# The end of a hybrid attention and state-space block: one root per tile, another order of additions, scalings and stores, and small work on GpSimd

**Profiler page.** One profiled execution on the slowest core, in us unless ns is written; L12 is line 12 of the kernel. 1 busy time (PEld: TensorE's weight loads), 2 busy tenths in 40 slices (PEclk: granted clock), 3 DMA queues, 4 the chain that ended last, 5 costly groups with the idle time before them and its releaser, 6 DMA issues.

```text
span 420.0 us, 7286 instructions
## 1 busy us (share of the span) xinstructions
PE 403.4 (96%) x2660; PEld 330.4 (79%) x2660; DVE 318.8 (76%) x712; ACT 209.5 (50%) x404; POOL 119.9 (29%) x158
## 2 busy tenths in 40 slices
PE   5899999999999999999999999999999999999992
PEld 4688888889778886777787778888888888887882
DVE  2779999899989999998998911172294387689995
ACT  6743497831455369887766632222222222356524
POOL 0364443265349830426251267300000000000000
PEclk9999999999999999999999999999999999999997
DMA  8996991833752147300110115986633333331005
GB/s 286 145 250 180 159 284 43 236 80 101 210 141 51 53 88 179 86 1 2 51 48 6 50 51 163 364 224 200 201 100 101 101 83 90 103 126 51 0 0 201
DMA packets 72835, 51.36 MB, mean 122 GB/s; under 512 B 20945, under 2 KB 65633, under 8 KB 72801
## 3 DMA queue, kind: packets, MB, share of 16 engines
q1 hardware_dynamic: 72496, 50.57, 45.6%
q10 hardware_dynamic: 304, 0.33, 0.2%
HBM read 46.37 MB, written 4.19 MB: 120 GB/s over the span
## 4 chain that ended last, share of the span: by engine, by line
PE 55%; DVE 31%; SPq 5%; ACT 3%; issue 3%; DMA 1%; DVEq 0%
PE bank L1214 16%; PE bank L1216 15%; PE bank L1215 15%; DVE bank L1640 6%; DVE X L1640 5%; PE bank L1497 3%; PE bank L1518 3%; PE bank L1479 2%; DVE prob L1987 2%; SPq L636 1%; DVE s5p L1640 1%; ACT prob L1079 1%; DVE pwt L1640 1%; DVE prob L2010 1%; DMA d_on_diagonal<-in_s_d 1%
## 5 line engine op out<-in xcount | busy, mean ns | idle before, releaser
L1214 PE MATMUL bank<-hT_lo,w_hi 128*128 128x512 f32 x288 | 114.8, 399 | 1.3 <-DVE hT_lo L1680 1.1
L1216 PE MATMUL bank<-hT_hi,w_hi 128*128 128x512 f32 x288 | 112.3, 390 | 0.0
L1215 PE MATMUL bank<-hT_hi,w_lo 128*128 128x512 f32 x288 | 112.2, 390 | 0.0
L819 POOL TENSOR_TENSOR w_lo<-raw,w_hi 128x256 fp32r<-128x256 f32 (+2 forms) x120 | 85.2, 741 | 83.1 <-ACT w_hi L868 72.4
L868 ACT ACTIVATE w_hi<-raw 128x1024 fp32r<-128x1024 f32 (+2 forms) x49 | 51.0, 1041 | 46.4 <-PE bank L1216 45.8
L1214 PEld LDWEIGHTS bank<-hT_lo,w_hi 128*128 128x128 f32 x288 | 54.1, 188 | 14.8 <-issue 3.0
L1216 PEld LDWEIGHTS bank<-hT_hi,w_hi 128*128 128x128 f32 x288 | 54.1, 188 | 11.6
L1215 PEld LDWEIGHTS bank<-hT_hi,w_lo 128*128 128x128 f32 x288 | 54.1, 188 | 10.5
L1079 ACT ACTIVATE prob<-prob,nmax 128x128 f32<-128x128 f32 (+2 forms) x64 | 35.1, 551 | 9.3 <-DVE nmax L1987 9.3
L1141 ACT ACTIVATE tmp<-bank 128x512 f32<-128x512 f32 x16 | 9.6, 598 | 59.0 <-PE bank L1216 56.5
L2089 DVE TENSOR_TENSOR w_lo<-raw,w_hi 128x1024 fp32r<-128x1024 f32 x18 | 22.0, 1225 | 13.9 <-ACT w_hi L868 13.8
(11 more groups left out here) (306 smaller groups left out, 792.0 us busy)
## 6 DMA issues: line engine op xcount, KB each, us to landing
raw<-in_w_in SPq DMA_DIRECT2D x28, 512.0 KB, 4.1
raw<-in_w_in SPq DMA_DIRECT2D x16, 256.0 KB, 4.0
b<-in_w_out SPq DMA_DIRECT2D x4, 1024.0 KB, 7.6
raw<-in_w_out SPq DMA_DIRECT2D x6, 512.0 KB, 3.8
x_sb<-in_x SPq DMA_DIRECT2D x4, 512.0 KB, 5.2
raw<-in_w_proj_s SPq DMA_DIRECT2D x4, 512.0 KB, 3.4
raw<-in_w_proj_nsa SPq DMA_DIRECT2D x8, 256.0 KB, 4.1
r_sb<-in_x SPq DMA_DIRECT2D x1, 2048.0 KB, 8.5
```

The lines of the kernel that those rows point to most:

```text
L819: ins = nc.gpsimd.tensor_tensor(lo[:, ks, cs], whole[:, ks, cs], hi[:, ks, cs].bitcast(F32), ALU.subtract)
L1214: nc.tensor.matmul(dst, w[0], x[1], start=first, stop=False, skip_group_check=True)
L1215: nc.tensor.matmul(dst, w[1], x[0], start=False, stop=False, skip_group_check=True)
L1216: return nc.tensor.matmul(dst, w[0], x[0], start=False, stop=last, skip_group_check=True)
```

**Timings so far.**

- time, median of 3: 421.72 us (421.6 to 421.86)
- profiled execution, its own time: 421.85 us
- its span, first to last instruction: 420.0 us
- TensorE busy: 403.4 us (96%)
- VectorE busy: 318.8 us (76%)
- ScalarE busy: 209.5 us (50%)
- GpSimd busy: 119.9 us (29%)
- mean granted TensorE clock: 0.994

**Computes.**

```python
    x = x + merged @ w_out[l]
    return rmsnorm(x, final_g)

def rmsnorm(x, g):
    xf = x.astype(jnp.float32)
    y = xf * lax.rsqrt(jnp.mean(xf * xf, axis=-1, keepdims=True) + RMS_EPS)
    return (y * g.astype(jnp.float32)).astype(x.dtype)
```

**Modification.**

- The low parts of the last product's two weight pieces (12 and 13) and of the four left sums `s4` are computed on GpSimd instead of VectorE; the last product's have a semaphore of their own. ScalarE makes the high parts of `s4` ahead of pieces 11 and 12.
- Tiles 2 and 3 get a root each (`tile_root`), and GpSimd makes the small sums: mean so far plus epsilon, and minus half of the mean.
- VectorE scales a tile's high half right behind its inverse; tile 0's high half ahead of tile 1's inverse.
- The stores go out in the order 2 low, 2 high, 3 low, 3 high, 0 high, 0 low, 1 high (SyncE), 1 low (ScalarE), instead of 2 low, 2 high, 3 low, 3 high, 1 high, 0 low, 0 high, and 1 low.

```diff
         def wait_piece_low(eng, p):
-            eng.wait_ge(piece_low, p + 1)
+            if PRODUCTS[p // 2] == "P3":
+                eng.wait_ge(last_low, p % 2 + 1)
+            else:
+                eng.wait_ge(piece_low, p + 1)
...
# SyncE
-            for i in (2, 3, 1, 0):
-                if i != 1:
-                    sp.wait_ge(y_ready[i], 1)
-                    sp.dma_start(out[0, P * i:P * i + P, 0:512], r_sb[:, i, 0:512]).then_inc(stored, 16)
-                sp.wait_ge(y_high_ready[i], 1)
-                sp.dma_start(out[0, P * i:P * i + P, 512:1024], r_sb[:, i, 512:1024]).then_inc(stored, 16)
+            for i, h in ((2, 0), (2, 1), (3, 0), (3, 1), (0, 1), (0, 0), (1, 1)):
+                sp.wait_ge((y_ready, y_high_ready)[h][i], 1)
+                sp.dma_start(out[0, P * i:P * i + P, 512 * h:512 * h + 512], r_sb[:, i, 512 * h:512 * h + 512]).then_inc(stored, 16)
...
# GpSimd
+            for k in range(4):
+                pl.wait_ge(s4_high, k + 1)
+                nc.gpsimd.tensor_tensor(s4_lo[:, k, :], merged_whole[4 + k][:, 0:256], s4_hi[:, k, :].bitcast(F32),
+                                        ALU.subtract).then_inc(s4_split, 1)
+            for p in (12, 13):
+                (hi, lo), whole = piece_parts(p), piece_whole(p)
+                pl.wait_ge(piece_high, p + 1)
+                nc.gpsimd.tensor_tensor(lo, whole, hi.bitcast(F32), ALU.subtract).then_inc(last_low, 1)
+            def minus_half_mean(i, n, squares):
+                pl.wait_ge(fin_sq, squares)
+                nc.gpsimd.tensor_scalar(rms[:, 1, i:i + 1], ssq4[:, i, n:n + 1], -0.5 / D, fin_part[:, 1, i:i + 1],
+                                        ALU.mult, ALU.add).then_inc(half_done, 1)
+            pl.wait_ge(fin_sq, 4)
+            nc.gpsimd.tensor_scalar(fin_part[:, 0, :], ssq4[:, :, 0], 1.0 / D, EPS, ALU.mult, ALU.add).then_inc(part_done, 1)
+            nc.gpsimd.tensor_scalar(fin_part[:, 1, :], ssq4[:, :, 0], -0.5 / D, -0.5 * EPS, ALU.mult, ALU.add).then_inc(minus_part_done, 1)
+            pl.wait_ge(minus_part_done, 1)
+            minus_half_mean(2, 1, 5)
+            minus_half_mean(3, 1, 6)
+            minus_half_mean(0, 1, 7)
+            pl.wait_ge(fin_sq, 8)
+            nc.gpsimd.tensor_scalar(fin_part[:, 0, 1:2], ssq4[:, 1, 1:2], 1.0 / D, fin_part[:, 0, 1:2], ALU.mult, ALU.add).then_inc(part_done, 1)
+            nc.gpsimd.tensor_scalar(fin_part[:, 1, 1:2], ssq4[:, 1, 1:2], -0.5 / D, fin_part[:, 1, 1:2], ALU.mult, ALU.add).then_inc(minus_part_done, 1)
+            pl.wait_ge(minus_part_done, 2)
+            minus_half_mean(1, 2, 9)
...
# ScalarE
-            for p in range(7, 13):
+            for p in range(7, 11):
                 high_part(p)
             for k in range(4):
                 ac.wait_ge(s4_made, k + 1)
                 nc.scalar.activation(s4_hi[:, k, :], merged_whole[4 + k][:, 0:256], ACT.Copy).then_inc(s4_high, 1)
+            for p in (11, 12):
+                high_part(p)
...
+            def tile_root(i, n, count, parts):
+                ac.wait_ge(fin_sq, count)
+                ac.wait_ge(part_done, parts)
+                nc.scalar.activation(rms[:, 2, i:i + 1], ssq4[:, i, n:n + 1], ACT.Sqrt, scale=1.0 / D, bias=fin_part[:, 0, i:i + 1])\
+                    .then_inc(fin_sqrt, 1)
+            ac.wait_ge(rg_done, 2)
             for t in range(2):
                 wait_read(ac, f"P5_{t}", 1)
                 square(2 + t, high, 1)
-            ac.wait_ge(part_done, 2)
-            nc.scalar.activation(rms[:, 2, 2:4], rms[:, 0, 2:4], ACT.Sqrt).then_inc(fin_sqrt, 1)
-            ac.wait_ge(rg_done, 2)
-            scale_low(2, 1)
+                tile_root(2 + t, 1, 5 + t, 1)
+                scale_low(2 + t, t + 1)
             wait_drained(ac, "P3_0")
             square(0, high, 1)
-            last_root(0, 1, 7)
+            tile_root(0, 1, 7, 1)
             wait_drained(ac, "P3_1a")
             square(1, slice(512, 768), 1)
-            scale_low(3, 1)
             wait_drained(ac, "P3_1b")
             square(1, slice(768, 1024), 2)
-            ac.wait_ge(part_done, 3)
-            last_root(1, 2, 9)
-            scale_low(0, 2)
-            scale_low(1, 3)
+            tile_root(1, 2, 9, 2)
+            scale_low(0, 3)
+            scale_low(1, 4)
...
# VectorE
-            def inverse(k, i, n, squares):
-                ve.wait_ge(fin_sq, squares)
-                ts(rms[:, 1, i:i + 1], ssq4[:, i, n:n + 1], -0.5 / D, fin_part[:, 1, i:i + 1], MUL, ADD)
-                inverse_root(fin_sqrt, k + 1, i, i + 1, root_done, k + 1)
-                return rms[:, 3, i:i + 1]
+            def inverse(k, i):
+                root, inv, t = (rms[:, n, i:i + 1] for n in (2, 3, 4))
+                ve.wait_ge(fin_sqrt, k + 1)
+                link(V.reciprocal(inv, root))
+                ve.wait_ge(half_done, k + 1)
+                stt(t, inv, rms[:, 1, i:i + 1], inv, MUL, MUL)
+                V.scalar_tensor_tensor(out=inv, in0=t, scalar=1.5, in1=inv, op0=ADD, op1=MUL).then_inc(root_done, 1)
+                ve.wait_ge(root_done, k + 1)
+                return inv
...
-            for k in range(4):
-                ve.wait_ge(s4_high, k + 1)
-                V.tensor_tensor(s4_lo[:, k, :], merged_whole[4 + k][:, 0:256], s4_hi[:, k, :].bitcast(F32), SUB).then_inc(s4_split, 1)
...
-            low_part(12)
             for t in range(2):
                 add_product(f"P4_{t}", 2 + t, low, [(f"P6_{t}", 1)])
-            low_part(13)
             ve.wait_ge(fin_sq, 4)
-            mean_so_far(slice(0, NT), ssq4[:, :, 0])
+            times_gain(slice(2, 4), low)
             add_product("P5_0", 2, high, [("P6_0", 2)])
-            times_gain(slice(2, 4), low)
+            inv = inverse(0, 2)
+            scaled_by_gain(2, high, inv, y_high_ready[2])
             add_product("P5_1", 3, high, [("P6_1", 2)])
             add_product("P5_1", 1, high, [("P6_1", 3)])
...
+            inv_3 = inverse(1, 3)
             add_product("P3_0", 0, high, [("P6_0", 3)])
-            scaled_by_gain(2, high, rms[:, 3, 2:3], y_high_ready[2])
+            scaled_by_gain(3, high, inv_3, y_high_ready[3])
             add_product("P3_1a", 1, slice(512, 768), [("P5_1", 2)])
-            scaled_by_gain(3, high, rms[:, 3, 3:4], y_high_ready[3])
+            inv_0 = inverse(2, 0)
             add_product("P3_1b", 1, slice(768, 1024), [("P5_1", 2)])
...
-            inv_0 = inverse(1, 0, 1, 7)
-            inv = inverse(2, 1, 2, 9)
+            scaled_by_gain(0, high, inv_0, y_high_ready[0])
+            inv = inverse(3, 1)
             scaled_by_gain(1, high, inv, y_high_ready[1])
-            scaled_by_gain(0, high, inv_0, y_high_ready[0])
```

More of the change, by code:

```diff
@@ L424, in build_program @@
         b_blocks_in = [sem(f"w_out_{n}_in") for n in ("11", "21", "12", "22")]
-        piece_high, piece_low, low_on_vector, t_made, s_split, s4_made, s4_high, s4_split = (sem(n) for n in (
+        piece_high, piece_low, low_on_vector, t_made, s_split, s4_made, s4_high, s4_split, last_low, half_done, minus_part_done = (sem(n) for n in (
             "piece_high_done", "piece_low_done", "w_low_on_vector", "w_out_combination_made", "merged_combination_split",
-            "s4_made", "s4_high_done", "s4_split"))
+            "s4_made", "s4_high_done", "s4_split", "last_product_low", "minus_half_mean_done", "minus_half_part_done"))
         w1_in, compressed = [sem("w1_even_in"), sem("w1_odd_in")], sem("compressed")
@@ L1174, in _, with scale_low @@
                 square(2 + t, low, 0)
+            def scale_low(i, roots):
+                ac.wait_ge(root_done, roots)
+                nc.scalar.activation(r_sb[:, i, low], r_sb[:, i, low], ACT.Copy, scale=rms[:, 3, i:i + 1]).then_inc(y_ready[i], 1)
+            def tile_root(i, n, count, parts):
[4 more added lines that the diff above has]
+            ac.wait_ge(rg_done, 2)
             for t in range(2):
```

**Predicted.** TensorE sets the pace until its last matmul at 412.25 us, the chain behind it the end. Output traffic ending 1.5 us earlier, less 0.2 for GpSimd's small sums, gave 420.4 us, range 419.9 to 421.3.

**Effect.** The kernel now needs 0.51% more time.

| | before | after |
|---|---|---|
| time, median | 421.7 us (421.53 to 421.94, 6 runs) | 423.78 us (423.62 to 424.01, 6 runs) |
| ratio to before, 95% interval | | 1.0051 (1.0041 to 1.0061) |
| profiled execution: its time, its span | 421.85 us, 420.0 us | 424.01 us, 421.8 us |

What follows compares the result with a forecast made beforehand.

Steps and rivals of the forecast that it cites:

- moving the low parts to GpSimd takes nothing off TensorE's path and only empties VectorE earlier: Up to the last matmul at 412.25 us: TensorE sets the pace, so the moved low parts only free VectorE sooner.
- TensorE does not wait: In the last 20 us of the kernel before, no wait of TensorE shows; its last matmul ends at 412.25 us.
- addition, square and root of the last half stay where they are: Behind the last matmul: addition 412.29, square 412.74, root 413.35 to 413.64 us, the same after the change.
- reciprocal and two small operations take 0.7: After the last root at 413.64 us: they take about 0.7, so tile 1's scaling runs from 414.35 to 415.05.
- only two stores remain behind the last scaling, 1.5 us less: Behind 415.1 us: two of 256 KB remain, traffic ends near 417.4 to 417.6 instead of 419.1, 1.5 us less.
- The 0.2 us for GpSimd's small sums: Allowance of 0.2 us taken off the gain for the small sums on GpSimd, which no row priced.
- The way to the other side: GpSimd answers late or slows VectorE; last addition slips 1 to 2 us, time 422.6 us; slower: chance 0.06.

**Why the prediction was wrong.**

The main cause of the 2.1 us: GpSimd's subtractions and VectorE's operations that read two operands from SBUF did not run side by side. Where they met, VectorE stood still until GpSimd had finished, and its gain multiplication of tiles 0 and 1 took 3.41 us instead of 1.22. With those subtractions cut to 16 columns the changed kernel took 420.2 us, with them put back on VectorE 421.54, and with one of them started some 1.7 us later, beside additions from PSUM, 421.44, against 423.78 as changed and 421.7 before.

The Trainium skill, page "SBUF — State Buffer", sections "Who interferes with whom" and "Summary: rules for kernel authors", says that a VectorE instruction with two SBUF inputs contends with a GpSimd instruction that reads SBUF, and that the second one to issue fully blocks until the first has finished. The trace agrees: the held operations end 1.08 us after GpSimd's, and the additions with one operand in PSUM keep their 0.6 us.

About 0.4 of the 2.1 us stays open. It lies outside the span: the time is 2.2 us longer than the span, instead of 1.8. That does not go with the standstills: it is 2.2 with the subtractions cut too, and 1.8 when the subtractions alone are moved, which brings the same standstills. It is also 1.8 with the subtractions back on VectorE and with one of them started later, so 0.4 us of what these two win lies there.

The steps, one by one:

- That moving the low parts to GpSimd takes nothing off TensorE's path and only empties VectorE earlier: this step failed. VectorE was rid of six operations, 3.9 us by the rows of before (1.21 twice, 1.5 for the four left sums), and lost some 4.5 us to standstills: 0.6 in the two subtractions at 389.7, 1.7 in the next two, 2.2 in the gain multiplication of tiles 0 and 1. All of the loss, but only 1.5 us of the relief (the left sums), lies ahead of the P6 additions. The gain multiplication of tiles 2 and 3, which waits 0.80 us for ScalarE's squares of the late additions, now stands ahead of the P5_0 addition too, and that addition ended 2.65 us later than before.
- That TensorE does not wait: it was true of before, where the P5_0 addition ended at 405.89 and the next matmul into that bank began at 406.50. That slack of 0.6 us was not looked at. It was used up, and TensorE waited 1.84 us. With the subtractions alone moved, in the old order, such a wait of 1.13 us sets the end: TensorE ends at 413.59 and the last addition starts at 413.70. In the new order the failure of the next step covers it: TensorE ends at 414.52, and the last addition starts at 415.93.
- That addition, square and root of the last half stay where they are, the root ending at 413.64: this failed too, and the root ended at 417.2. With one root after the other, the last addition hangs on the P5_0 addition: their starts lay 8.07 us apart (407.86 and 415.93). They lay as far apart with the subtractions back on VectorE (406.07 and 414.15) and with one of them started later (405.43 and 413.50), where TensorE had no such wait. From 405.20, where the P5_0 addition started before, the same 8.07 us lead to 413.3, an estimate from these rows: 1.0 us behind the 412.29 that the forecast kept. So the step needed a VectorE that is really emptied. With the subtractions cut, the P5_0 addition started at 403.62, the last addition waited for TensorE, and the root ended at 413.27, as forecast. With them back on VectorE the chain cost what the stores won: 421.54 us.
- That reciprocal and two small operations take 0.7: they took 0.64 (417.26 to 417.90).
- That only two stores remain behind the last scaling, 1.5 us less: the mechanism held, with 5.0 us from the last addition to the end of the traffic instead of 6.8. With the subtractions cut, the time was 1.5 us under before.
- The 0.2 us for GpSimd's small sums: a sum of 128x1 took 0.27 us. They held nothing up here: the last ended at 417.34, under the root, and VectorE needed it at 417.46.
- The way to the other side was named, GpSimd slowing VectorE as they run together, at 422.6 us, and given a chance of 0.06. The mechanism was right; the size was not: the last addition slipped by 3.6 us, not 1 to 2. (420.4 and a slip of 1 to 2 add up to 421.4 to 422.4, so the 422.6 is not quite its own sum.) The chance was too low. In this stretch GpSimd had been idle since 269 us, so no row there has the two engines side by side, but rows of before have them earlier:

```profile
52.31 0.18 DVE L1741 COPY powers<-powers 128x16 f32<-128x16 f32 x1
...
56.17 0.61 DVE L1741 COPY powers<-powers 128x16 f32<-128x16 f32 x1
57.51 0.67 DVE L1640 TENSOR_TENSOR pwt<-powers 128x32 f32<-128x32 f32 x1
58.22 0.19 DVE L1640 TENSOR_TENSOR pwt<-powers 128x32 f32<-128x32 f32 x1
...
104.12 1.43 DVE L1640 TENSOR_TENSOR bank<-X,bank 128x512 f32<-128x512 f32 x2
```

GpSimd subtracts from 55.23 to 58.13 and from 102.99 to 105.81. Beside it a multiplication with two SBUF operands takes 0.67 us instead of the 0.19 of its twin just after, and a copy of 128x16 within SBUF 0.61 instead of 0.18; the two operations with an operand in a PSUM bank take 0.7 us each, as their twins do without GpSimd. So the standstill could be seen before the change, and it goes by the operands: operations of the same kind (TENSOR_TENSOR) are held with two SBUF operands and not with one in PSUM.

The new order has its own part in the size. With it VectorE's lateness costs more: putting the gain multiplication of tiles 2 and 3 behind the P5_0 addition brought 422.62 us, 1.2 us back. But the move of the subtractions alone, in the old order, already cost 1.3 us (423.04). What each half of the new order, roots or stores, brings by itself was not tried.

**What to carry to other kernels.**

Work moved to GpSimd cost VectorE nothing here only where VectorE meanwhile read an operand from PSUM: line up GpSimd's large operations with VectorE's reads of PSUM, by a semaphore if need be, before counting the relief. Look at the operand names in the rows (SBUF tensors alone, or a bank); a single SBUF operand is no safe sign, as the held copy of 128x16 shows. Look for the same pairing elsewhere in the trace of before, where its price may already stand. Ask which chain starts with the delayed operation (here the roots in series, 8.07 us), and how much slack the buffer has that it frees (here 0.6 us in front of TensorE). An instruction that is much longer than its twin of the same shape, with no idle time beside it, is a sign of such a standstill.

**What the runs showed of the hardware that was not expected.**

- GpSimd's subtraction of 128x1024 took 2.39 us beside a VectorE that was waiting for it, VectorE's own 1.21 us. Where GpSimd began under a VectorE operation on two SBUF operands, it was the one to be held: 2.88 us for the same size, and 1.12 instead of 0.21 us for 16 columns.
- The standstill also reaches tiny operations: GpSimd's scaling of 128x4 values, 0.20 us the second time, took 1.22 us as it began at 406.78 beside the gain multiplication of tiles 2 and 3 (406.72 to 407.95). Here it delayed nothing; with that multiplication put behind the P5_0 addition, a root on ScalarE waited 0.79 us for the same sum.
